# Reordering the instructions of a chunked attention stage in an encoder block

### What is the reference?

```python
def chunk_attention(q, k, v, rel_bias):
    # q, k, v: (B, S, H, Dh); each chunk of 64 attends to itself and 8 previous chunks
...
    scores = jnp.einsum('bnqhd,bnkhd->bhnqk', qc, kb).astype(jnp.float32) * (HEAD_DIM ** -0.5)
...
    scores = scores + bias[None, :, None]
...
    p = jax.nn.softmax(scores, axis=-1).astype(v.dtype)
    out = jnp.einsum('bhnqk,bnkhd->bnqhd', p, vb)

def reference(...):
    x = x + 0.5 * swiglu(rmsnorm(x, ffn1_norm), ffn1_w_gate, ffn1_w_up, ffn1_w_down)
    h = rmsnorm(x, mix_norm)
    u = h @ w_in                      # pool channels, q, k, v: 512 each
...
    y_pool = pool_mixer(u_pool, pool_w, pool_scale) @ w_branch_pool
    y_attn = chunk_attention(q, k, v, rel_bias) @ w_branch_attn
    gates = jax.nn.sigmoid(h @ w_gate + b_gate).reshape(b, s, 2, d)
    merged = gates[:, :, 0] * y_pool + gates[:, :, 1] * y_attn
    x = x + merged @ w_out
    x = x + 0.5 * swiglu(rmsnorm(x, ffn2_norm), ffn2_w_gate, ffn2_w_up, ffn2_w_down)
    return rmsnorm(x, final_norm)
```

### What was edited?

Only the order in which attention's instructions are recorded changes; the arithmetic stays. The zero fill of a unit is recorded by a function of its own, after the bias addition of the next unit. The gate matmuls of an output tile are four pieces of two where they were two pieces of four, and are recorded at five places in a pair. The loop runs over pairs: the last products of a pair are recorded between the first units of the next, and the division at a pair's end is recorded behind the third unit's scores of the next pair. Four of the eight pool products are recorded among the last five units, and the others between the products behind them; their PSUM banks change.

```diff
--- before.py
+++ after.py
@@ -687,7 +687,7 @@
 
                         def fn(t):
                             ins = None
-                            for kc in range(lo, lo + 4):
+                            for kc in range(lo, lo + 2):
                                 w0 = (m % 4) * 1024 + kc * 128
                                 ins = t.matmul(bank_ap(b), ring[:, sl[0], w0:w0 + 128], hs[:, kc, cols],
                                                start=(kc == 0), stop=(kc == 7))
@@ -697,7 +697,7 @@
                             P.op("dve", lambda e: e.tensor_copy(out=za_ap(m, s), in_=bank_ap(b)),
                                  reads=[B_bank[b]], writes=[B_za[m][s]])
                     return run
-                return [chunk(0, False), chunk(4, True)]
+                return [chunk(lo, lo == 6) for lo in (0, 2, 4, 6)]
             for mq in range(2):
                 sl = [None]
 
@@ -751,10 +751,13 @@
                 pi = nxt("P", 4)
                 P.op("act", (lambda e: e.activation(out=P_aps[pi], in_=both, func=AF.Exp)),
                      reads=[B_bank[b0], B_bank[b0 + 1]], writes=[B_P[pi]])
-                if zero:
+                state[i] = pi
+
+            def issue_zero(i):
+                pi = state[i]
+                if UNITS[units[i][2]][2]:
                     zap = P_aps[pi].rearrange("p (e t) -> p e t", e=2)[0:64, :, 448:512]
                     P.op("dve", lambda e: e.memset(zap, 0.0), writes=[B_P[pi]])
-                state[i] = pi
 
             def issue_PV(i):
                 s, p, u = units[i]
@@ -787,31 +790,69 @@
                          reads=[B_bank[OB[1]]], writes=[br])
                     P.op("act", (lambda e: e.activation(out=rr, in_=rr, func=AF.Exp, scale=-1.0)),
                          reads=[br], writes=[br])
-                    P.op("dve", (lambda e: e.tensor_tensor(out=ATT[:, p, s * 512:(s + 1) * 512], in0=bank_ap(OB[0]),
-                                                           in1=rr, op=ALU.mult)),
-                         reads=[B_bank[OB[0]], br], writes=B_attp[p][s])
+                    divide.append(lambda: P.op("dve", (lambda e: e.tensor_tensor(
+                        out=ATT[:, p, s * 512:(s + 1) * 512], in0=bank_ap(OB[0]), in1=rr, op=ALU.mult)),
+                        reads=[B_bank[OB[0]], br], writes=B_attp[p][s]))
+
+            divide = []
+
+            def d(k):
+                for _ in range(k):
+                    if dense:
+                        dense.pop(0)()
 
             n = len(units)
-            for i in range(n):
+            slw = None
+            for i in range(0, n, 5):
+                last = i == n - 5
                 issue_S(i)
-                u = units[i][2]
-                if i >= 2 and u == 2:
-                    for _ in range(4):
-                        if dense:
-                            dense.pop(0)()
-                if i >= 2:
+                tick()
+                if i:
+                    issue_zero(i - 1)
                     issue_PV(i - 2)
+                    d(1)
+                    issue_PV(i - 1)
+                else:
+                    d(1)
+                issue_S(i + 1)
+                issue_zero(i)
                 tick()
-            slw = load_slot("PW")
-            handoff(flat(B_q), flat(B_yp))
+                d(2)
+                issue_S(i + 2)
+                if divide:
+                    divide.pop(0)()
+                issue_zero(i + 1)
+                d(5 if last else 3)
+                issue_PV(i)
+                issue_S(i + 3)
+                issue_zero(i + 2)
+                tick()
+                if last:
+                    slw = load_slot("PW")
+                    for g in range(3):
+                        handoff(B_q[g], B_yp[g])
+                    for g in range(2):
+                        pool_w(slw, g, 0, DB[nxt("dense", 2)])
+                d(1)
+                issue_PV(i + 1)
+                issue_S(i + 4)
+                issue_zero(i + 3)
+                if last:
+                    for s, g in ((0, 2), (1, 0)):
+                        pool_w(slw, g, s, DB[nxt("dense", 2)])
+                    handoff(B_q[3], B_yp[3])
+                d(1)
+                issue_PV(i + 2)
+                tick()
+            issue_zero(n - 1)
+            pool_w(slw, 3, 0, nxt("spool", 2))
             issue_PV(n - 2)
-            for s in range(2):
-                for g in range(4):
-                    if s == 0 and g == 2:
-                        issue_PV(n - 1)
-                    pool_w(slw, g, s, nxt("spool", 4))
-            while dense:
-                dense.pop(0)()
+            pool_w(slw, 1, 1, DB[nxt("dense", 2)])
+            pool_w(slw, 2, 1, DB[nxt("dense", 2)])
+            issue_PV(n - 1)
+            divide.pop(0)()
+            pool_w(slw, 3, 1, nxt("spool", 2))
+            assert not dense
 
         def gates_phase(mt):
             handoff(B_mx, B_vw)
```

### What does the profiler show before the change?

How to read it: one execution, slowest core, us unless ns; L and a number is a source line. 1 busy time by engine, 2 the same in 40 slices (tenths; PEclk the granted TensorE clock), 3 DMA queues, 4 the chain that set the end, 5 groups by cost and what they waited for, 6 DMA issues and landing times.

```text
span 1623.3 us, 20082 instructions; the slowest of 8 cores (1620.9 to 1623.3 us)
## 1 busy us (share of the span) xinstructions
PE 1521.5 (94%) x7312; PEld 673.9 (42%) x7312; DVE 503.2 (31%) x824; ACT 453.4 (28%) x670; POOL 65.8 (4%) x128
## 2 busy tenths in 40 slices
PE   3899999999987799999999999999987899999997
PEld 1344444444432244444444444444432344444443
DVE  1222313211453354421123321113533355322113
ACT  2313212211344543312212311112345533311111
POOL 0000000001000000000000000000000000000000
PEclk9999999999998899999999999999989799999998
DMA  9473345998521142643364993346311233443332
GB/s 198 120 130 62 54 80 99 190 170 138 95 53 27 27 78 52 133 76 70 54 124 76 177 215 62 54 80 102 57 27 27 52 66 65 79 78 62 54 54 104
DMA packets 31247, 142.85 MB, mean 88 GB/s; under 512 B 2736, under 2 KB 3120, under 8 KB 20528
## 3 DMA queue, kind: packets, MB, share of 16 engines
q0 software_dynamic: 17856, 115.09, 40.8%
q1 hardware_dynamic: 13296, 26.48, 5.3%
HBM read 248.25 MB, written 8.39 MB: 158 GB/s over the span
## 4 chain that ended last, share of the span: by engine, by line
PE 86%; ACT 5%; DVE 4%; issue 3%; DMA 1%; DVEq 0%; ACTq 0%; SPq 0%
PE ps L375 80%; PE ps L692 4%; PE ps L391 2%; ACT Pt L752 2%; ACT ftmp L752 2%; DVE ps L748 2%; DMA xs<-xT 1%; DVE hs L405 1%; PE ps L740 1%; DVE xs L405 1%; PE ps L775 1%; DVE areg L697 0%; ACT L399 0%; ACT rtmp L399 0%; DVE areg L405 0%
## 5 line engine op out<-in xcount | busy, mean ns | idle before, releaser
L375 PE MATMUL ps<-hs,ring 128*128 128x512 bf16 x3808 | 840.1, 381 | 15.3 <-DVE hs L405 13.1
L375 PEld LDWEIGHTS ps<-hs,ring 128*128 128x128 bf16 x3808 | 373.8, 98 | 469.9 <-issue 25.8
L375 PE MATMUL ps<-areg,ring 128*128 128x512 bf16 x2144 | 485.5, 379 | 4.6 <-ACT areg L664 2.7
L375 PEld LDWEIGHTS ps<-areg,ring 128*128 128x128 bf16 x2144 | 209.4, 98 | 258.4 <-issue 9.4
L471 DVE TENSOR_TENSOR areg<-ftmp,ps 128x512 bf16<-128x512 f32 x198 | 135.8, 687 | 532.8 <-PE ps L375 505.1
L469 ACT ACTIVATE ftmp<-ps 128x512 f32<-128x512 f32 x198 | 118.3, 597 | 515.6 <-PE ps L375 514.5
L387 ACT ACTIVATE sqt<-xs 128x512 bf16<-128x512 f32 x120 | 74.5, 629 | 359.0 <-DVE xs L481 304.9
L481 DVE SCALAR_TENSOR_TENSOR xs<-ps,xs 128x512 f32<-128x512 f32 x72 | 49.6, 690 | 254.8 <-PE ps L375 254.8
L315 POOL DMA_DIRECT2D ring<-wst x124 | 65.6, 529 | 1495.7 <-PE ps L375 1111.3
L692 PE MATMUL ps<-hs,ring 128*128 128x512 bf16 x256 | 76.8, 468 | 0.0
L740 PE MATMUL ps<-areg,Kt 64*128 64x384 bf16 (+3 forms) x256 | 34.5, 329 | 44.7 <-ACT Pt L752 21.2
(11 more groups left out here) (55 smaller groups left out, 475.7 us busy)
## 6 DMA issues: line engine op xcount, KB each, us to landing
ring<-wst POOLq DMA_DIRECT2D x82, 1024.0 KB, 9.6
ring<-wst POOLq DMA_DIRECT2D x40, 704.0 KB, 7.5
outT<-xs SPq DMA_DIRECT2D x16, 512.0 KB, 12.1
xs<-xT SPq DMA_DIRECT2D x3, 2048.0 KB, 24.5
areg<-xT SPq DMA_DIRECT2D x3, 1536.0 KB, 16.3
xs<-xT SPq DMA_DIRECT2D x8, 512.0 KB, 14.2
biasT<-bt SPq DMA_DIRECT2D x1, 1024.0 KB, 34.1
Pt<-xT SPq DMA_DIRECT2D x3, 256.0 KB, 16.5
```

The lines of the kernel that those rows point to most:

```text
L375: ins = t.matmul(out_ap, l, r, start=(i == 0), stop=(i == n - 1))
```

### What were the times without the change?

| | |
|---|---|
| time, median of 3 runs | 1625.17 us (1625.16 to 1625.22) |
| profiled execution, its time and its span | 1624.83 us and 1623.3 us |
| TensorE matmul busy, of the span | 1521.5 us, 94% |
| VectorE and ScalarE busy | 503.2 us (31%) and 453.4 us (28%) |
| mean granted TensorE clock of that core | 0.973 |
| score matmuls, L740, both attention stages | 34.5 us in 256 |
| exponentials, L752, both stages | 82.0 us in 80, 1024 ns each |
| bias additions, L748, both stages | 45.6 us in 80 |
| gate A matmuls, L692, both stages | 76.8 us in 256 |

### Faster or slower?

The kernel now needs 4.2% less time.

The changed kernel takes 1557.27 us against 1625.2 us: 67.9 us less, a ratio of 0.958 with a 95% interval of 0.956 to 0.960. The profiled execution has a span of 1555.9 us on its slowest core, against 1623.3 us. In some executions, whatever the kernel, the cores of one die run slower at a lower granted clock (1613.68 us in one of four of the changed kernel): the ratios leave these out, the times are medians of all executions, and only the 1571.4 us further down is the mean of the two undisturbed executions of four.

What follows compares the result with a forecast made beforehand. The prediction took a chain through in-order queues as the attention stages' bound, then TensorE. 62 us from sixteen pairs, minus 6 for first and last pairs, plus 4 for pool products: 60 us off, 1565 us, range 1546 to 1588.

Steps and rivals of the forecast that it cites:

- The main cause: Attention stages, VectorE queue: fill waits for exponential, next bias addition stands behind it; exponentials 1.81 us apart for 1.02 us of work.
- The bound after the change: Attention stages: TensorE sets the period, 8.4 us a pair at full clock, 9.0 us with hand-overs and some clock loss.
- These two terms: Attention stages: first and last pairs gain less, minus 6 us; pool products partly hidden, plus 4 us for two stages.
- The pool term: End of both attention stages: pool products, scaling 3.56 us for six after the last unit, partly hidden, plus 4 us.
- The role of the gate matmuls: Attention pairs: 16 gate matmuls in one place, 3.41 us for 15, delay score matmuls; spread, they fill between waits.
- the rival: Attention stages: small matmul pieces lower TensorE's clock to 0.63, 13.3 us a pair, about 1632 us; slower given 0.03.

### Why was the prediction right?

The forecast was 60 us off by reordering alone, to 1565 us within 1546 to 1588; measured were 67.9 us off, 1557.27 us.

**The main cause was named, and it is shown.** The prediction said that VectorE's in-order queue bound the stage: the zero fill waits for an exponential, the next unit's bias addition stands behind the fill, and so the exponentials came 1.81 us apart for 1.02 us of work. With the fills alone moved behind the next addition, the old kernel took 1573.55 us, 51.7 of the 67.9 us. With the fills alone put back, the new kernel took 1599.07 us, 41.8 us more. No other part that was tried came near: the gate matmuls spread alone gave 6.8 us, put back into one place they cost 10.1 us. The 1.81 us held for two of the five gaps of a pair only; the others were 2.08, 3.22 and 3.73 us. The fill lay in the 3.22 us too, ahead of two copies of gate results and the addition, so its move shortened a pair by more than the 1.81 us would suggest: by 3.5 us, with the 3.73 us gap at the pair's end as it was. The Trainium skill, "TensorE: Matmul & The Clock Gate", section "Architectural detail: the array is 16× 32×32, not 1× 128×128", states that VectorE and ScalarE take their queues strictly in order; this case's trace agrees, with an addition, whose scores had been computed over a microsecond before, starting only 0.10 us after a fill started that had itself waited 1.32 us for its exponential.

**The bound after the change was right.** The prediction took TensorE as the longest engine, 8.4 us a pair at full clock, and put the period at 9.0 us. Measured are 8.73 us a pair in the middle of the stage, with TensorE busy for 8.45 of them at a granted clock of 1.00 and waiting some 0.3 us a pair for another engine.

**Where the 8 us beyond the forecast came from.** The prediction took 3.9 us off each of sixteen pairs, took back 6 us because the first and last pairs of a stage gain less, and added 4 us for pool products partly hidden at the end of the two stages. The twelve middle pairs gained 50.4 us where 3.9 us a pair make 47: the period was put 0.3 us too long. The first pairs, the last pairs and the stage ends together gained 15.2 us where the terms make 13.6 us. These two terms can't be judged one by one, because the new order moves work from the first stretch of a stage into its last. The pool term has no run of its own and stays open. With the fills moved and the gate matmuls spread, but the pair ends and the pool products as before, the stretch from the seventh logarithm to the gate stage had already fallen from 14.40 to 12.31 us in the first stage and from 14.56 to 11.68 us in the second; in the changed kernel, where it holds one unit more, it is 11.04 and 13.47 us. Some 2 us of the gain lie outside the attention stages or in the spread between cores, and are not explained.

**The role of the gate matmuls was told only in part.** The prediction had the block of 16 gate matmuls in one place as a fault, behind which score matmuls come late, and the spread pieces as filler. But the block lay over the longest gap of the pair: 3.73 us between two exponentials, while a logarithm, an exponential and the division stand in front of the next addition. Spread alone, the matmuls left that wait bare: TensorE waited 15.8 us for the division in one stage, and the time fell by 6.8 us only. With the fills moved as well, spreading gave nothing that the runs can tell (1571.4 against 1573.55 us, a pair 9.44 against 9.21 us). In the changed kernel, where the pair ends, the division and the pool products had moved too, it was worth 10.1 us. Nor did those moves shorten a middle pair without it: 9.26 us, against 9.21 us with the fills alone. Only both together brought 8.73 us. The pair ends, the division and the pool products took the time from 1571.4 to 1557.27 us. In the traces 11.1 us of this lie in the two attention stages, and 8.5 of them in the twelve middle pairs, where no pool product is recorded; there the division is worth 3.1 us (put back at once, it cost 3.2 us of time), which by difference leaves some 5 us to the pair ends. The pair ends and the pool products were not run alone.

**The clock went the other way than the rival had it.** The strongest counter-case was a lower clock from matmuls in small pieces, 0.63 and 1632 us. The granted clock in the stage rose from 0.86 to 1.00. It came with the change and was not the cause of the gain. In the kernel before, a pair at a clock of 0.99 and the next pair at 0.82 both took 12.65 us. With the gate matmuls spread alone the clock rose to 0.92 and the time fell by 0.4%. With the fills moved alone it rose to 0.99 with the block of matmuls still in place.

### What carries over to other kernels?

On an engine that takes its queue in order, look for a cheap instruction that waits long and stands ahead of one that is ready: here a 0.17 us fill held up an addition, and moving it was worth 3.2% of the kernel. Before a block of independent work is spread as filler, see which wait it lies over; spread out it uncovers that wait. Here the spreading gave 6.8 us alone, nothing that the runs can tell with the fill moved, and 10.1 us in the kernel in which the work at a pair's end had been moved too. The Trainium skill, "Perfetto Trace Analysis", section "Optimization Strategy", advises to find what blocks the engine in question in its gaps and to make it start sooner or end faster. The traces here agree: TensorE's largest waits in the first stage were 17.2 us for exponentials, behind these stood the fill, and moving it was worth 51.7 us.

### What did the runs show of the hardware?

The granted clock stayed at 1.00 in the middle of the stage with the fills moved alone, although TensorE was idle there for 0.25 to 0.37 us several times a pair. In the kernel before, with idle times of 0.2 to 2.3 us, it was 0.83 over the six middle pairs of the first stage, but one of these pairs had 0.99 in spite of idle times of 1.83, 0.86 and 0.95 us.

A lower granted clock did not lengthen a pair of the kernel before: pairs at 0.99, 0.82 and 0.78 took 12.65 us each.

Exponentials that have nothing to wait for start 0.92 us apart although each is recorded as 1.02 us long (504.60 and 505.52 with the fills moved alone), so the recorded time of one overstates what it costs ScalarE in a run of them.
